# Mixture of experts behind attention and S5: block pairs interleaved on TensorE, and token places rotated by the expert's number

### What does this kernel compute?

```python
g_top = jnp.argmax(g_logits, -1)                 # group of 8 experts
e_logits = e_logits[tok_ids, g_top]
top_v, top_i = lax.top_k(e_logits, 2)
w = jax.nn.softmax(top_v, -1) * p_group
expert = g_top[:, None] * 8 + top_i
...
def run_block(args):                             # rows of one expert
    rows, e = args
    xb = x_pad[rows]
    hb = jax.nn.silu(xb @ w_gate[e]) * (xb @ w_up[e])    # 1024 -> 256
    return hb @ w_down[e]                                # 256 -> 1024
...
out = jax.ops.segment_sum(y_assign, tok_s, num_segments=N)
```

### Which lines change?

Four things change. (1) On TensorE the two blocks of a pair are interleaved: the second block's gate and up products are cut into two halves, one before and one behind the turning of the first block's hidden values; its turning and that of the next tokens stand between the two down products. (2) ScalarE takes both silus before both result copies. (3) The place of a token in its block is rotated by e(e-1)/2 modulo 64, e being the number of its expert. (4) The down part of slot 4 is loaded before the first rows are kept, no longer behind its gates.

```diff
             for e in (0, 1):
                 expert(e, e, None)
+            down_part(4, 4)
...
             sp_.wait_ge(s_womm, 2 * TT)
-            for e in (4, 5):
-                expert(e, e, None)
+            gate_part(4, 4)
+            expert(5, 5, None)
             keep_rows(TT - 1)
...
-            def gate_up(i, c):
+            def gate_up(i, c, part=None):
+                if part != 1:
+                    gate_up_waits(i, c)
+                k = c % NSLOT
+                for x in range(KC) if part is None else range(4 * part, 4 * part + 4):
+                    for h in range(2):
+                        m = pe.matmul(ps[2 + c % 2][64 * h:64 * h + 64, 0:DE], xgT[:, x, BLK * (c % 2):BLK * (c % 2 + 1)],
+                                      gates[k][:, x * 512 + h * DE:x * 512 + (h + 1) * DE],
+                                      start=(x == 0), stop=(x == KC - 1))
+                if part != 0:
+                    m.then_inc(s_gu, 1)
...
-            def step(i, c):
+            def second(i, c):
+                gate_up(i, c + 1, 0)
+                turn_hidden(i, c)
+                gate_up(i, c + 1, 1)
+                down(i, c)
+                turn_hidden(i, c + 1)
+                turn_tokens(4 * i + (c // 2 + 1))
+                down(i, c + 1)
+
+            def pair(i, j):
+                c = FORCED + j
                 gate_up(i, c)
-                if c % 2 == 1:
-                    turn_tokens(4 * i + (c // 2 + 1))
-                turn_hidden(i, c)
-                down(i, c)
+                with pe.If(UN * i + (j + 1) < extra):
+                    second(i, c)
+                with pe.Else():
+                    turn_hidden(i, c)
+                    down(i, c)
...
-            def step(i, c):
+            def second(i, c):
+                silu(i, c + 1)
+                result(i, c)
+                result(i, c + 1)
...
             dve.wait_ge(s_hit, TT)
             dve.wait_ge(s_dve, n_dve[0])
+            spread = r4[15].rearrange("p k t -> p (k t)")
+            put(dve.scalar_tensor_tensor(spread, best.rearrange("p k t -> p (k t)"), -1.0, best.rearrange("p k t -> p (k t)"),
+                                         ALU.add, ALU.mult))
...
-            link(dve.tensor_copy(lo_u, flat(r4[7])))
-            put(dve.tensor_scalar(hi_u, lo_u, 6, None, ALU.logical_shift_right))
-            dve.wait_ge(s_dve, n_dve[0])
+            put(dve.tensor_copy(hi_u, flat(r4[7])))
+            link(dve.scalar_tensor_tensor(spread, spread, 0.5, flat(r4[7]), ALU.mult, ALU.add))
+            put(dve.tensor_scalar(hi_u, hi_u, 6, None, ALU.logical_shift_right))
+            link(dve.tensor_copy(lo_u, spread))
             link(dve.tensor_scalar(lo_u, lo_u, BLK - 1, None, ALU.bitwise_and))
```

More of the change, by code:

```diff
@@ L792, in turn_tokens, with gate_up_waits @@
                 m.then_inc(s_xt, 1)
-            def gate_up(i, c):
+            def gate_up(i, c, part=None):
[9 more added lines that the diff above has]
+                    m.then_inc(s_gu, 1)
+            def gate_up_waits(i, c):
                 n, k = UN * i + c, c % NSLOT
@@ L801, in gate_up @@
                     pe.wait_ge(s_h, n - 1)
[L802 to L807, removed]
             def turn_hidden(i, c):
@@ L850, in _ @@
             turn_tokens(1)
-            for c in range(2, FORCED):
-                step(0, c)
+            for c in range(2, FORCED, 2):
+                gate_up(0, c)
+                second(0, c)
             pe.wait_ge(s_idr, 1)
@@ L855, in _ @@
             with pe.Fori(0, (MAXB - FORCED) // UN) as i:
-                for j in range(UN):
-                    with pe.If(UN * i + j < extra):
-                        step(i, FORCED + j)
+                with pe.If(UN * i < extra):
+                    pair(i, 0)
+                    for j in range(2, UN, 2):
+                        with pe.If(UN * i + j < extra):
+                            pair(i, j)
             def residual(t):
@@ L1057, in result, with pair @@
                 act.copy(yb[c % 2], ps[6 + c % 2][:, :]).then_inc(s_ye, 1)
-            def step(i, c):
-                silu(i, c)
-                result(i, c)
-            for c in range(FORCED):
-                step(0, c)
+            def second(i, c):
+                silu(i, c + 1)
+                result(i, c)
+                result(i, c + 1)
+            def pair(i, j):
+                c = FORCED + j
+                silu(i, c)
+                with act.If(UN * i + (j + 1) < extra):
+                    second(i, c)
+                with act.Else():
+                    result(i, c)
+            for c in range(2):
+                silu(0, c)
+                result(0, c)
+            for c in range(2, FORCED, 2):
+                silu(0, c)
+                second(0, c)
             act.wait_ge(s_idr, 1)
@@ L1067, in _ @@
             with act.Fori(0, (MAXB - FORCED) // UN) as i:
-                for j in range(UN):
-                    with act.If(UN * i + j < extra):
-                        step(i, FORCED + j)
+                with act.If(UN * i < extra):
+                    pair(i, 0)
+                    for j in range(2, UN, 2):
+                        with act.If(UN * i + j < extra):
+                            pair(i, j)
             for t in range(TT):
```

### Where does the old version spend its time?

One profiled execution on the slowest core, in us unless ns is written; L12 is line 12 of the kernel. 1 busy time (PEld: TensorE's weight loads), 2 busy tenths in 40 slices (PEclk: granted clock), 3 DMA queues, 4 the chain that ended last, 5 costly groups with the idle time before them and its releaser, 6 DMA issues.

```text
span 993.2 us, 14475 instructions
## 1 busy us (share of the span) xinstructions
PE 892.3 (90%) x4962; PEld 501.5 (50%) x4962; DVE 307.6 (31%) x812; ACT 173.9 (18%) x396; POOL 161.5 (16%) x260
## 2 busy tenths in 40 slices
PE   8999999999999999999979888988888887777865
PEld 3445876554444444445845555555555544343432
DVE  5990665761111111144731111111111111111117
ACT  1222148751000000100101111111111111111110
POOL 2010014430000000000022222222222222121210
PEclk9999999999999999999989999999999999999988
DMA  8342824029222220161799999999999999999555
GB/s 309 71 88 94 104 34 160 2 75 418 96 85 89 88 90 4 72 272 43 312 394 417 416 421 422 423 421 418 420 425 418 422 420 425 423 421 425 248 182 220
DMA packets 44553, 255.36 MB, mean 257 GB/s; under 512 B 15163, under 2 KB 15691, under 8 KB 28100
## 3 DMA queue, kind: packets, MB, share of 16 engines
q1 hardware_dynamic: 33988, 244.42, 62.2%
q0 software_dynamic: 10240, 9.64, 3.7%
q10 hardware_dynamic: 288, 0.81, 0.2%
HBM read 257.32 MB, written 21.04 MB: 280 GB/s over the span
## 4 chain that ended last, share of the span: by engine, by line
PE 63%; SPq 22%; DMA 6%; DVE 5%; issue 3%; ACT 1%; DVEq 0%; ACTq 0%; POOLq 0%
PE ps L665 19%; PE ps L804 9%; SPq L354 9%; SPq L347 8%; PE ps L443 6%; PE ps L701 6%; PE ps L824 5%; DMA reg_bo<-experts 4%; PE ps L435 3%; PE ps L622 2%; PE ps L578 2%; SPq L352 2%; PE ps L600 2%; PE ps L504 2%; SPq L411 1%
## 5 line engine op out<-in xcount | busy, mean ns | idle before, releaser
L804 PE MATMUL ps<-arena,reg_a 128*64 128x256 f32 x1024 | 118.2, 383 | 9.7 <-DMA arena<-experts 7.8
L1539 DVE TENSOR_TENSOR small<-reg_u,ps 128x128 f32<-128x128 f32 x62 | 17.9, 288 | 349.1 <-ACT reg_u L1050 349.1
L665 PE MATMUL ps<-xT,arena 128*128 128x512 f32 x256 | 111.2, 592 | 0.0
L804 PEld LDWEIGHTS ps<-arena,reg_a 128*64 128x64 f32 x1024 | 84.2, 138 | 52.4 <-issue 30.1
L1671 POOL DMA_INDIRECT ye_scratch<-reg_bo,reg_u x62 | 62.8, 1014 | 231.7 <-ACT reg_bo L1057 226.1
L665 PEld LDWEIGHTS ps<-xT,arena 128*128 128x128 f32 x256 | 48.6, 190 | 61.2 <-issue 61.2
L824 PE MATMUL ps<-arena,small 128*64 128x512 f32 x256 | 63.7, 616 | 13.8 <-DVE small L1546 13.0
L1057 ACT COPY reg_bo<-ps 128x512 f32<-128x512 f32 x62 | 36.4, 586 | 208.3 <-PE ps L824 208.3
L665 PE MATMUL ps<-reg_u,arena 128*128 128x512 f32 x128 | 57.5, 592 | 0.0
L701 PE MATMUL ps<-reg_a,reg_bo 128*128 128x512 f32 x128 | 55.8, 593 | 0.0
L443 PE MATMUL ps<-xT,reg_bo 128*128 128x512 f32 x128 | 55.7, 595 | 0.0
(11 more groups left out here) (277 smaller groups left out, 1155.7 us busy)
## 6 DMA issues: line engine op xcount, KB each, us to landing
arena<-experts SPq DMA_DIRECT2D x32, 2048.0 KB
arena<-experts SPq DMA_DIRECT2D x32, 1024.0 KB
reg_bo<-experts SPq DMA_DIRECT2D x8, 2048.0 KB
reg_a<-experts SPq DMA_DIRECT2D x8, 2048.0 KB
arena<-mid_w SPq DMA_DIRECT2D x8, 1792.0 KB, 7.4
xT<-experts SPq DMA_DIRECT2D x7, 2048.0 KB
x<-experts SPq DMA_DIRECT2D x7, 2048.0 KB
reg_bo<-experts SPq DMA_DIRECT2D x8, 1024.0 KB
```

Source lines behind the costliest of these rows:

```text
L665: m = pe.matmul(ps[bank][:, :], w[:, (o + c) * P:(o + c + 1) * P], rhs[:, c, :], start=(c == 0), stop=(c == nk - 1))
L804: m = pe.matmul(ps[2 + c % 2][64 * h:64 * h + 64, 0:DE], xgT[:, x, BLK * (c % 2):BLK * (c % 2 + 1)], gates[k][:, x * 512 + h * DE:x * 512 ...
```

### How long did it take before?

| what | value |
|---|---|
| median of 3 runs | 995.13 us (994.78 to 995.26) |
| the profiled execution | 994.91 us |
| its span | 993.2 us |
| TensorE (PE) matmuls busy | 892.3 us, 90% of the span |
| blocks of experts | 62 |
| experts on TensorE | 492.98 to 957.0 us |

### Did it help?

Faster: a run takes 1.3% less time than it did.

The changed kernel took 981.57 us in the median of four runs (980.24 to 982.84), the kernel before 994.95 us beside it: 0.9865 of the time, with an interval of 0.9848 to 0.9882. That is 13.4 us faster. The profiled execution took 982.84 us, its span is 981.1 us. It is the slowest of the four, so differences of a microsecond between two spans prove little here; the runs of this kernel spread over 2.6 us, those of the kernel before over 0.6 us.

What follows compares the result with a forecast made beforehand. The prediction took the DMA engines to set the pace in the experts. Its terms, 2 (interleaving) + 12 (rotation) + 0.5 (early load) - 0.2 (VectorE) = 14 us, gave 981 us, range 974 to 991; faster 0.89.

Steps and rivals of the forecast that it cites:

- the tail of the loads: End of the weight loads: DMA share falls 0.89, 0.39, 0.15, so engines run dry one after another while the slowest owes gates.
- the gathers and scatters: Software queue's row moves, 9.64 MB, in the experts: rows in the lowest of 64 places probably load some DMA engines more.
- The size of that term: End of the weight loads: rotation by e(e-1)/2 spreads the row moves over the DMA engines, worth 11 to 13 us.
- The even end: End of the weight loads: the same busy time, 14.3 us, spread evenly over the engines would end at 934.3 us.
- The other end: End of the weight loads before the change, taken as some 947 us.
- The interleaving: TensorE, sixty blocks: idle 0.86 and 0.43 us per block removed, but waits for weights replace it; worth almost nothing.
- 2 us from the last pair: Last two blocks on TensorE, 942.4 to 957.0 us: weights nearly all there, so interleaving gains some 2 us.
- The early down part: Slot 4, start of the experts: loading 1 MB earlier mostly widens the DMA hole at 503 to 506 us; 0 to 1 us.
- the extra VectorE operation: Routing path: one more VectorE operation costs about 0.2 us.
- The rival named: TensorE's clock halves in the pair's gathered idle time, pairs outlast their 15 us of loads; about 1005 us; slower 0.06.
- The sum: Whole kernel: 2 + 12 + 0.5 - 0.2 = 14 us gained, giving 981 us.

### Why the forecast total came out, and two of its terms did not

**The main cause.** The kernel got faster because rotating the tokens' places in their blocks evens out the 16 DMA engines. With the rotation alone on the kernel before, it took 980.7 us beside 995.4 us, 14.7 us off; with everything but the rotation it took 997.9 us, slower than before. The 255 MB and the 420 GB/s are the same in all these runs. What moved is the moment when the last expert's gates are there: 949.8 us with the rotation off, 935.3 us with it. The end follows in step: from the issue of the load of the kept rows (2 MB for the second layer norm), which waits for the last gate products, to the end of the span it is 39.3 to 40.5 us in all nine traces.

**Why the places matter.** The forecast had read that from the tail of the loads, where the DMA share fell 0.89, 0.39, 0.15 in stretches of 10 us: some engines still owed weights while others were idle. The rate fits: 60 GB/s at a share of 0.15 of 16 engines is 25 GB/s for each busy one, so the late engines were not slower than in the middle (a sixteenth of 420 GB/s is 26.3), they had more to move. The forecast held that the gathers and scatters, whose rows always stood in the lowest of 64 places, load some engines more. That step was right, and the run with everything else kept and the rotation off shows it: 0.89, 0.38, 0.17 and 16.4 us more.

Which places share an engine was narrowed down by two more factors of the rotation. The load of an engine can be counted from the experts that the reference's routing chooses for these inputs: a row is gathered once (4 KB, at its place, plus 64 in the odd blocks) and scattered as two halves (2 KB each, at its place and 64 on). The excess in the table is the fullest engine's load less the mean of 524 KB, divided by 26.3 GB/s, a sixteenth of 420 GB/s; the counts are worked out, the last two columns measured.

| rotation, modulo 64 | fullest engine, four places and the four 32 on | excess | last gates release TensorE | median |
|---|---|---|---|---|
| none | 1079 KB | 21.1 us | 949.75 us | 997.9 us |
| times 32 | 1079 KB | 21.1 us | 950.14 us | 996.2 us |
| times 16 | 772 KB | 9.4 us | 940.50 us | 987.1 us |
| as in the change | 586 KB | 2.3 us | 935.28 us | 981.6 us |

The map with the place modulo 16 would have given nothing for the rotation times 16, and eight places in a row sharing an engine would have given nearly all of the gain there and most of it for the rotation times 32. The runs gave two thirds, and nearly nothing (1.8 of 16.4 us, with the last gates no earlier). With four places and the four 32 places on, the order and the steps fit: against the change's rotation, the counted excess is 18.8, 18.8 and 7.1 us more, the last gates came 14.5, 14.9 and 5.2 us later, between 0.73 and 0.79 of it each time. That map is the formula of the Trainium skill, "DMA: Bandwidth & Descriptors", section "The descriptor swizzle", which states it for a transfer over 128 partitions, engine = 8 * (partition >> 6) + ((partition >> 2) & 7). The traces here agree with it for gathers and scatters by indices too, in so far as four times can. They show that places 32 apart belong together, and not how many neighbours do: two places in a row, with those 32, 64 and 96 on, counted in the same way give 1122, 1122, 795 and 590 KB, in the order of the table, and fit as well. No record here names the engine of a packet. Why the delay is about three quarters of the counted excess was not tried.

**The size of that term.** The forecast took 11 to 13 us, as the distance from an even end at 934.3 us, worked out from the shares, to an end of the loads at "some 947 us". The even end was right: the last gates came at 935.3 us. The other end was set too early. With the rotation off the last gates were there at 949.75 us, and with it times 32 at 950.14 us; in the kernel before the last block began at 949.76 us without waiting for them. The share of 0.15 in the last stretch, 2.4 engines in the mean, was two or three engines busy to its end. The term measured 14.5 us in the traces, 14.7 us in the times of the rotation alone.

**The interleaving: wrong in sign.** The forecast was right that shortening TensorE's idle pieces buys nothing while the weights set the pace: sixty blocks interleaved with the last pair left in its old order were 1.0006 of the time before, with the interval from 0.9997 to 1.0015. It then expected 2 us from the last pair, because the weights were "nearly all there". That step failed. In the old order TensorE comes to the last gates about when they land (idle for 0.15 us ahead of them before, 0.27 us with the rotation alone), so reaching them sooner only adds a wait: 3.70 us interleaved with the rotation off, 3.31 us with it. Evening out the engines does not change that.

The interleaving also lengthens the way behind those gates. From their arrival to the last gate product it is 5.7 us interleaved and 3.7 us in the old order. About 0.4 us of the 2.0 us is the first block's turning, which now stands between the two halves. The larger part is the clock: the idle time, now in one piece of 3.3 us, is followed by gate products at a granted clock of 0.62 (window 935 to 938 us), where 1.0 is 2.4 GHz and 0.5 is 1.2 GHz, and 16 of them took 3.27 us where they take 1.95 us at full clock. In the two interleaved kernels with the rotation times 16 and times 32 the waits ahead of the last gates were 1.89 and 2.20 us, the clock stayed at 1.00, and the same way took 4.1 us. The last gate product releases the load of the kept rows. The first block's down products (1.9 us) stand behind it, and so do not delay that load.

Interleaving and early load together cost 0.28% (0.17 to 0.38%) with the rotation off, and putting back the last pair alone takes most of that away (0.06%, -0.03 to 0.15%). With every pair interleaved and the rotation times 32, which brings nothing by the count, the kernel was 0.11% (0.02 to 0.21%) slower than before. So the cost is small and varies, and that the clock makes most of it is read from the traces; no run changed the clock alone. On the rotated kernel the difference is not resolved: the rotation alone took 980.7 us, the whole change 981.6 us, and with its last pair in the old order 981.3 us. So the sign is shown with the rotation off only.

**The early down part: right.** The forecast was 0 to 1 us, because the DMA engines already had a hole right behind. With the load put back the kernel took 982.9 us, a ratio of 0.9864 beside 0.9865. The hole shows it: the share from 500 to 503 us is 0.25 with the early load and 0.96 without. The forecast's 0.2 us for the extra VectorE operation is as long as the operation, 0.16 us in the trace; its effect on the time is too small for these runs.

**The rival named.** A clock that falls in the gathered idle time does occur, but in single pairs and not for good: the granted clock is 0.91 in the windows of 40 us from 760 to 880 us. The DMA share stays at 1.01 in the same windows, so no pair became longer than its loads there; it costs where nothing hides it, at the end. The 1005 us of that rival were not worked out from a row.

**The sum.** The forecast of 981 us and the measured 981.6 us agree more closely than the terms do: the rotation was put 2 to 3 us too low, and the interleaving, put at 2 us gained, gained nothing and cost up to 2.5 us where it could be measured. The two errors have opposite signs; that the total is within 1 us is luck, that the rotation carries it is not.

### What carries over to other kernels?

Where the DMA engines bound a kernel, look at how their mean share falls at the end: here a slow fall meant that single engines had more to move than the others, and the distance from the even end (share times time, added up) to the arrival of the last tile was what balancing was worth. Rows gathered or scattered by index loaded the engines unevenly here, because places filled from zero pile up; a rotation that steps through all places costs two or three small operations. And in a software pipeline that waits for loads, take the work that is ready ahead of the wait. Moved behind it, that work gathers the idle time in one piece, and here the products after waits of 3.3 and 3.7 us ran largely at half the clock, which cost time in the last pair.

### What did the runs show of the hardware?

- Places 32 apart behave as the same for the DMA engines: with rows moved by 0 or 32 places the kernel took 996.2 us, with rows moved by 0, 16, 32 or 48 places 987.1 us, and spread over all places 981.6 us.
- 8.4 MB of gathered and scattered rows (1024 rows, 4 KB each way) go beside 195 MB of weights (62 times 3 MB). With the rows always in the lowest places the last gates came 14.5 us later than with the rows spread, though their number and the total rate are the same (8.4 MB at 420 GB/s is 20 us for all engines together).
- The granted clock does not follow from the length of the last wait alone. The 16 gate products behind waits of 3.31 and 3.70 us took 3.27 and 3.20 us, those behind 1.89 and 2.20 us took 1.95 us (full clock), and in two other pairs those behind 2.06 and 2.10 us took 2.96 and 2.72 us.
- The kernels with interleaving or rotation spread by 1.6 to 3.2 us over their runs, the kernel before by 0.6 to 1.6 us in the same comparisons. Why was not looked into.
